# Another order for the stages ahead of an expert stream, and query projections split in halves between its sums

## What was changed

The order ahead of the stream: V is projected right behind Q and the first tile of K; the other tiles of K and all of the gate G are put between the steps of retention. The two halves of the last projection's weights trade places in the ring, and so do the slots that lie in them. Of virtual tile 0, two groups of four (`HERE`) stay on VectorE and two go to TensorE. The PSUM banks are set apart for the sums from `ffn_t` of tile 3 on, no longer from tile 0 on. Since engines now empty banks in another order than `PLAN`, that order is written out (`EMPTY_ORDER`). In the stream a later head's query of eight matmuls is cut in two fours, one behind each group of sums; ScalarE copies it one group later.

```diff
-WEIGHT_ORDER = [S_A, S_B, S_Q, S_K, S_G, S_V, S_OUT, S_OUT + 1]
+WEIGHT_ORDER = [S_A, S_B, S_Q, S_K, S_V, S_G, S_OUT + 1, S_OUT]
+HERE = 2
...
-    order += glu(S_A, *late) + glu(S_B, *late) + rows(S_Q, *range(TILES)) + rows(S_K, *range(TILES)) + rows(S_G, 0)
-    order += blocks("ln_mean") + rows(S_G, 1) + blocks("ln_var") + rows(S_G, 2, 3, SAMPLE)
-    order += rows(S_V, 0) + head(0) + rows(S_V, 1) + scores(0) + head(1) + out(0) + rows(S_V, 2) + scores(1) + back(0)
-    order += mix(0, 0) + out(1) + head(2) + mix(0, 1) + scores(2) + back(1) + rows(S_V, 3) + turn("ffn_t", 0)
-    order += query(0) + keys(0) + out(2) + head(3) + rows(S_V, SAMPLE) + scores(3) + mix(1, 0) + back(2) + mix(1, 1)
-    order += out(3) + head(4) + scores(4) + turn("ffn_t", 1) + query(1) + keys(1) + back(3) + out(4) + mix(2, 0)
-    order += back(4) + mix(2, 1) + mix(3, 0) + turn("ffn_t", 2) + query(2) + mix(3, 1)
-    order += keys(2) + mix(4, 0) + turn("ffn_t", 3) + query(3) + mix(4, 1) + keys(3)
-    return order + turn("ffn_t", 4) + query(4) + sums(1, 0) + keys(4) + sums(1, 1)
+    order += glu(S_A, *late) + glu(S_B, *late) + rows(S_Q, *range(TILES)) + rows(S_K, 0) + rows(S_V, *range(TILES))
+    order += blocks("ln_mean") + rows(S_G, 0) + blocks("ln_var") + head(0) + rows(S_K, 1) + scores(0) + rows(S_K, 2)
+    order += out(0) + rows(S_K, 3) + back(0) + rows(S_K, SAMPLE) + mix(0, 0) + rows(S_G, 1) + head(1) + mix(0, 1)
+    order += scores(1) + rows(S_G, 2) + turn("ffn_t", 0) + out(1) + query(0) + head(2) + keys(0) + rows(S_G, 3)
+    order += back(1) + scores(2) + rows(S_G, SAMPLE) + mix(1, 0) + out(2) + mix(1, 1) + head(3) + back(2) + scores(3)
+    order += mix(2, 0) + out(3) + turn("ffn_t", 1) + head(4) + query(1) + back(3) + scores(4) + keys(1) + mix(2, 1)
+    order += out(4) + mix(3, 0) + back(4) + mix(3, 1) + mix(4, 0) + turn("ffn_t", 2) + mix(4, 1) + query(2)
+    order += turn("ffn_t", 3) + keys(2) + sums(0, 2) + query(3) + sums(0, 3) + keys(3) + turn("ffn_t", 4)
+    return order + query(4) + sums(1, 0) + keys(4) + sums(1, 1)
...
-FIRST_SUM = JOB[("ffn_t", 0, 0)]
+FIRST_SUM = JOB[("ffn_t", 3, 0)]
...
-PLACE = [6, 7, 4, 5, 8, 9, 10, 0, 1, 2, 3]
+PLACE = [6, 7, 4, 5, 8, 9, 10, 2, 3, 0, 1]
...
             mixed_root(0)
+            retention_root(1)
+            decayed_keys(2)
             pool.wait_ge(s_idx, 1)
             pool.wait_ge(s_pe, JOB[("ret_yT", 1)] + 1)
             gathers(0, 0, 2)
+            pool.wait_ge(s_pe, JOB[("qkvg", S_G, SAMPLE)] + 1)
+            gathers(0, 2, 4)
             retention_root(2)
             decayed_keys(3)
-            pool.wait_ge(s_pe, JOB[("qkvg", S_V, SAMPLE)] + 1)
-            gathers(0, 2, 4)
...
-                    return {0: {1: lambda: later_query(head + 1, 0), 3: lambda: later_query(head + 1, 1)},
-                            1: {1: lambda: later_query(head + 1, 2), 3: lambda: later_scores(head + 1)}}.get(m, {})
+                    return {0: {2: lambda: later_query(head + 1, 0)},
+                            1: {0: lambda: later_query(head + 1, 1), 2: lambda: later_query(head + 1, 2),
+                                3: lambda: later_scores(head + 1)}}.get(m, {})
...
             top_second(1)
-            mix_add(2, 0)
+            mix_add(3, 0)
             top_sums(1)
-            mix_add(2, 1)
-
-            gate_scales(0)
-            weigh(0, 0)
-            mix_add(3, 0)
+            weigh(0, 1)
+            mix_add(3, 1)
             peer_norm(2)
-            mix_add(3, 1)
-            sum_here(0)
-            weigh(0, 1)
+            mix_add(4, 0)
+            sum_here(1)
+            peer_norm(3)
+            mix_add(4, 1)
+            peer_norm(4)
+            weigh(0, 2)
             first_scores(2)
+            weigh(0, 3)
             top_first(2)
-            mix_add(4, 0)
-            peer_norm(3)
-            weigh(0, 2)
-            sum_here(1)
             top_second(2)
-            mix_add(4, 1)
-            top_sums(2)
-            weigh(0, 3)
-            sum_here(2)
-            peer_norm(4)
-            first_scores(3)
...
-                    for k in range(KD):
+                    for k in range(part * KD // 2, (part + 1) * KD // 2):
                         last = mm(out, weights[:, k, i * KEYS:(i + 1) * KEYS], hT[:, k, 0:SEQ], start=k == 0,
                                   stop=k == KD - 1)
...
-                    return {0: lambda: later_query(head + 1, 0), 2: lambda: later_query(head + 1, 1)}
+                    return {g: lambda g=g: later_query(head + 1, g // 2, g % 2) for g in range(GROUPS)}
                 if m == 1:
-                    return {0: lambda: later_query(head + 1, 2), 2: lambda: later_scores(head + 1)}
+                    return {0: lambda: later_query(head + 1, 2, 0), 1: lambda: later_query(head + 1, 2, 1),
+                            2: lambda: later_scores(head + 1)}
```

More of the change, by code:

```diff
@@ L154, in plan, with named @@
     order += turn("norm_t", SAMPLE) + glu(S_A, (0, 1), (1, 1)) + glu(S_B, (0, 0), (0, 1), (1, 0), (1, 1))
-    order += glu(S_A, *late) + glu(S_B, *late) + rows(S_Q, *range(TILES)) + rows(S_K, *range(TILES)) + rows(S_G, 0)
-    order += blocks("ln_mean") + rows(S_G, 1) + blocks("ln_var") + rows(S_G, 2, 3, SAMPLE)
-    order += rows(S_V, 0) + head(0) + rows(S_V, 1) + scores(0) + head(1) + out(0) + rows(S_V, 2) + scores(1) + back(0)
-    order += mix(0, 0) + out(1) + head(2) + mix(0, 1) + scores(2) + back(1) + rows(S_V, 3) + turn("ffn_t", 0)
-    order += query(0) + keys(0) + out(2) + head(3) + rows(S_V, SAMPLE) + scores(3) + mix(1, 0) + back(2) + mix(1, 1)
-    order += out(3) + head(4) + scores(4) + turn("ffn_t", 1) + query(1) + keys(1) + back(3) + out(4) + mix(2, 0)
-    order += back(4) + mix(2, 1) + mix(3, 0) + turn("ffn_t", 2) + query(2) + mix(3, 1)
-    order += keys(2) + mix(4, 0) + turn("ffn_t", 3) + query(3) + mix(4, 1) + keys(3)
-    return order + turn("ffn_t", 4) + query(4) + sums(1, 0) + keys(4) + sums(1, 1)
+    order += glu(S_A, *late) + glu(S_B, *late) + rows(S_Q, *range(TILES)) + rows(S_K, 0) + rows(S_V, *range(TILES))
[7 more added lines that the diff above has]
+    return order + query(4) + sums(1, 0) + keys(4) + sums(1, 1)
+def named(text):
+    return [tuple(int(p) if p.isdigit() else p for p in word.split(".")) for word in text.split()]
 PLAN = plan()
@@ L171 @@
 JOB = {name: n for n, name in enumerate(JOBS)}
-EMPTIED = {name: sum(BY[other[0]] == BY[name[0]] for other in JOBS[:n + 1]) for name, n in JOB.items()}
+EMPTY_ORDER = {"dve": named("""
+norm_t.0.0 norm_t.0.1 norm_t.1.0 norm_t.1.1 norm_t.2.0 norm_t.2.1 norm_t.3.0 norm_t.3.1 norm_t.4.0 norm_t.4.1
+ln_mean.0 ln_mean.1 ln_var.0 ln_var.1 ret_scores.0 ret_out.0 ret_state.0 mix_out.0.0 ret_scores.1 mix_out.0.1
+ret_out.1 ret_state.1 scores.0 ret_scores.2 mix_out.1.0 ret_out.2 ret_state.2 mix_out.1.1 ret_scores.3 mix_out.2.0
+ret_out.3 ret_state.3 ret_scores.4 mix_out.2.1 scores.1 ret_out.4 ret_state.4 mix_out.3.0 mix_out.3.1 mix_out.4.0
+mix_out.4.1 scores.2 scores.3 scores.4
+"""), "act": named("""
+glu.4.0.0 glu.4.1.0 glu.4.0.1 glu.4.1.1 glu.5.0.0 glu.5.0.1 glu.5.1.0 glu.5.1.1 glu.4.2.0 glu.4.2.1 glu.4.3.0
+glu.4.3.1 glu.5.2.0 glu.5.2.1 glu.5.3.0 glu.5.3.1 qkvg.0.0 qkvg.0.1 qkvg.0.2 qkvg.0.3 qkvg.0.4 qkvg.1.0 qkvg.2.0
+qkvg.2.1 qkvg.2.2 qkvg.2.3 qkvg.2.4 qkvg.3.0 ret_qT.0 ret_kT.0 qkvg.1.1 qkvg.1.2 qkvg.1.3 ret_yT.0 qkvg.1.4 qkvg.3.1
+ret_qT.1 ret_kT.1 qkvg.3.2 ffn_t.0.0 ffn_t.0.1 query.0 ret_qT.2 ret_kT.2 qkvg.3.3 ret_yT.1 qkvg.3.4 ret_qT.3 ret_kT.3
+ret_yT.2 ffn_t.1.0 ffn_t.1.1 ret_qT.4 ret_kT.4 query.1 ret_yT.3 ret_yT.4 ffn_t.2.0 ffn_t.2.1 query.2 ffn_t.3.0
+ffn_t.3.1 query.3 ffn_t.4.0 ffn_t.4.1 query.4
+""")}
+EMPTIED = {name: n + 1 for order in EMPTY_ORDER.values() for n, name in enumerate(order)}
 BANKS = 8
@@ L381, in _ @@
             sp.wait_ge(s_pe, JOB[("glu", S_B, CT - 1, 1)] + 1)
+            weight_rows(S_V)
+            sp.wait_ge(s_pe, JOB[("qkvg", S_Q, SAMPLE)] + 1)
             weight_rows(S_G)
-            sp.wait_ge(s_pe, JOB[("qkvg", S_Q, SAMPLE)] + 1)
-            weight_rows(S_V)
             sp.wait_ge(s_u, 1)
@@ L387, in _ @@
             sp.dma_start(conv_sample, u[:, :, EXT - PAD:EXT]).then_inc(s_convout, 16)
-            sp.wait_ge(s_pe, JOB[("qkvg", S_K, SAMPLE)] + 1)
+            sp.wait_ge(s_pe, JOB[("qkvg", S_V, SAMPLE)] + 1)
             weight_rows(S_OUT)
@@ L392, in _ @@
             sp.dma_start(head_flat[0], head_weights[0]).then_inc(s_hw[0], 16)
-            sp.wait_ge(s_pe, JOB[("qkvg", S_G, SAMPLE)] + 1)
+            sp.wait_ge(s_pe, JOB[("qkvg", S_K, SAMPLE)] + 1)
             weight_rows(S_OUT + 1)
@@ L480, in _ @@
             decayed_keys(0)
-            for t in range(1, TILES):
-                rotary(t)
+            rotary(1)
             retention_root(0)
             decayed_keys(1)
-            retention_root(1)
-            decayed_keys(2)
+            for t in range(2, TILES):
+                rotary(t)
             def mixed_root(t):
@@ L543, in square_sum, with emptied @@
```

(215 more changed lines are left out.)

15 lines of the change are left out of this document (6 added, 9 removed).

## What the kernel has to compute

```python
def _token_mixers(h, ...):                     # h = RMSNorm(x)
    z = h @ w_in                               # columns q | k | v | gate g | conv a | conv b
    q = _rotary(heads(q), pos); k = _rotary(heads(k), pos) * 128 ** -0.5
    s_new, o = lax.scan(step, ret_state, (blocks of q, k, v))      # retention with decay
    y_ret = jax.nn.silu(g) * (normalised o) * ret_gn_gain
    y_conv = jax.nn.silu(layer_norm(depthwise_conv31(a * jax.nn.sigmoid(b))))
    return jnp.concatenate([y_ret, y_conv], -1) @ w_out

def block(xb):                                 # xb = RMSNorm(x + mixers)
    qry = (xb @ peer_query).reshape(P, PEER_HEADS, 2, PEER_KEY_DIM)
    scores = jnp.einsum('phsd,hsnd->phsn', qry, keys)
    top_s, top_i = lax.top_k(scores, PEER_TOPK)
    cand = top_s[:, :, 0, :, None] + top_s[:, :, 1, None, :]
    best_s, best_c = lax.top_k(cand.reshape(P, PEER_HEADS, -1), PEER_TOPK)
    expert = (ia * PEER_KEYS + ib)             # from best_c through top_i
    gate = jax.nn.softmax(best_s, axis=-1)
    u_rows = peer_down[expert]
    act = jax.nn.gelu(jnp.einsum('pd,ped->pe', xb, u_rows))
    return jnp.einsum('pe,ped->pd', gate * act, peer_up[expert])
```

## The kernel as it stood

| | before |
|---|---|
| median of 3 runs | 1781.42 us (1781.1 to 1783.23) |
| profiled execution, its own time | 1783.14 us |
| its span | 1781.3 us |
| TensorE busy | 1489.7 us (84%) |
| VectorE busy | 1183.2 us (66%) |
| GpSimd busy | 738.4 us (41%) |
| ScalarE busy | 503.7 us (28%) |
| DMA, mean over the span | 340 GB/s |
| chain of waits, by engine | PE 44%, DMA 40%, DVE 7%, ACT 4% |

### Its profile

How to read it: one execution, slowest core, us unless ns; L and a number is a source line. 1 busy time by engine, 2 the same in 40 slices (tenths; PEclk the granted TensorE clock), 3 DMA queues, 4 the chain that set the end, 5 groups by cost and what they waited for, 6 DMA issues and landing times.

```text
span 1781.3 us, 13942 instructions
## 1 busy us (share of the span) xinstructions
PE 1489.7 (84%) x3944; PEld 704.7 (40%) x3944; DVE 1183.2 (66%) x2554; ACT 503.7 (28%) x1587; POOL 738.4 (41%) x624
## 2 busy tenths in 40 slices
PE   6999977945979978987798889779887986787876
PEld 5744454523533533443344334334433442333322
DVE  2796742487477766667676777666766777776654
ACT  2102211122233332333233233333332333323241
POOL 1004502134254545444444545454544455454452
PEclk9999998976999989999899999899989999889999
DMA  5211203169899999999999999999999999999995
GB/s 223 83 62 74 71 1 118 59 273 396 318 422 421 421 421 422 419 407 421 421 387 423 421 418 409 422 421 421 422 421 421 382 423 421 422 421 421 421 421 238
DMA packets 84988, 606.02 MB, mean 340 GB/s; under 512 B 10896, under 2 KB 11152, under 8 KB 13232
## 3 DMA queue, kind: packets, MB, share of 16 engines
q0 software_dynamic: 78336, 570.46, 77.7%
q1 hardware_dynamic: 6576, 34.68, 5.1%
HBM read 601.84 MB, written 2.88 MB: 339 GB/s over the span
## 4 chain that ended last, share of the span: by engine, by line
PE 44%; DMA 40%; DVE 7%; ACT 4%; issue 3%; POOL 1%; ACTq 1%; DVEq 0%; SPq 0%; POOLq 0%
DMA arena<-experts,expert 39%; PE ps L1379 20%; PE ps L1248 11%; PE ps L1346 6%; DVE arena L1080 4%; PE ps L1241 3%; ACT weight L713 2%; ACT late L724 1%; PE ps L1318 1%; POOL arena L499 1%; DMA xs<-x_prompt 1%; PE ps L1230 1%; PE ps L1351 1%; ACT gl L710 1%; DVE xs L1089 1%
## 5 line engine op out<-in xcount | busy, mean ns | idle before, releaser
L1379 PE MATMUL ps<-arena,late 128*128 128x512 f32 x2112 | 1008.1, 635 | 206.5 <-ACT late L724 204.3
L499 POOL DMA_INDIRECT arena<-experts,expert x544 | 670.7, 1233 | 805.0 <-PE ps L1379 632.0
L1080 DVE CUSTOM_DVE_ANT_0 arena<-arena,hn 128x1024 f32<-128x1024 f32 x544 | 655.7, 1224 | 370.5 <-DMA arena<-experts,expert 364.0
L1379 PEld LDWEIGHTS ps<-arena,late 128*128 128x128 f32 x2112 | 419.5, 203 | 780.0 <-issue 596.9
L710 ACT ACTIVATE gl<-dots 128x4 f32<-128x4 f32 x136 | 27.9, 205 | 813.3 <-DVE dots L1080 813.3
L724 ACT ACTIVATE late<-cst,weight 128x128 f32<-128x128 f32 x528 | 168.7, 390 | 9.4 <-issue 0.3
L1248 PE MATMUL ps<-arena,hT 128*128 128x512 f32 (+1 forms) x320 | 142.4, 603 | 12.5 <-DVE hn L927 12.5
L713 ACT ACTIVATE weight<-gl,gate 128x1 f32<-128x1 f32 x544 | 115.7, 283 | 9.3
L1346 PE MATMUL ps<-hT,region_b 128*128 128x512 f32 x224 | 100.5, 602 | 9.7 <-issue 9.7
L842 DVE SCALAR_TENSOR_TENSOR region_b<-region_b,par 128x574 f32<-128x574 f32 x120 | 92.6, 813 | 4.5
L1248 PEld LDWEIGHTS ps<-arena,hT 128*128 128x128 f32 (+1 forms) x320 | 55.3, 175 | 95.6 <-issue 95.5
(11 more groups left out here) (133 smaller groups left out, 833.4 us busy)
## 6 DMA issues: line engine op xcount, KB each, us to landing
arena<-weights SPq DMA_DIRECT2D x8, 2048.0 KB, 8.6
region_b<-head_weights SPq DMA_DIRECT2D x8, 1152.0 KB, 9.5
arena<-experts,expert POOLq DMA_INDIRECT x544
xs<-x_prompt SPq DMA_DIRECT2D x4, 512.0 KB, 5.6
y_prompt<-xs SPq DMA_DIRECT2D x4, 512.0 KB, 2.8
cst<-consts SPq DMA_DIRECT2D x1, 836.0 KB, 21.6
hn<-gain_ffn SPq DMA_DIRECT2D x1, 512.0 KB, 5.8
region_b<-gain_ffn SPq DMA_DIRECT2D x1, 512.0 KB, 3.6
```

Source lines behind the costliest of these rows:

```text
L499: pool.indirect_dma_start(rows_of(n), None, experts, bass.IndirectOffsetOnAxis(ap=expert[:, vt % BUFS, k:k + 1], axis=0))\
L1080: last = v.tensor_tensor_reduce(out=rows_of(n)[:, 0:D], in0=rows_of(n)[:, 0:D], in1=hn[:, tile_of(vt)], scale=1.0, scalar=0.0, op0=ALU.mul ...
L1379: last = mm(ps[:, 2 * (vt % 2) + half, :], diag[:, n % DIAGS, :], rows_of(n)[:, D + half * SEC:D + (half + 1) * SEC], start=k == 0, stop=k ...
```

## Forecast, written ahead of the run

The prediction took the gathers to bound the kernel from about 490 us on; about 17 us from an earlier start plus 5 us in the stream made 22 us, so 1759 us, 1740 to 1777 in 8 of 10 cases.

## Measured

The edit saved 2.9% of the run time.

The changed kernel takes 1731.28 us (median of 4 runs, 1729.03 to 1732.69) against 1782.33 us of the kernel before, measured beside it: a ratio of 0.9713, 95% interval 0.9696 to 0.9730, so 51 us faster. The forecast was 1759 us, 22 us faster, in a range from 1740 to 1777. The direction was right, the size less than half, and the time lies under the range.

The account below looks back on a forecast made before the run.

Parts of the forecast that it names:

- the right sign: Whole kernel: faster by over 0.2% with chance 0.82, within 0.2% with 0.06, slower with 0.12.
- what bounds the kernel: From about 490 us on: bound by gathers, 544 of 2.49 us each at 421 GB/s, 1355 us in all.
- the sum of the start: Ahead of the stream: first TensorE wait gone, half of VectorE's 10.2 us, last projection moved ahead; about 17 us.
- TensorE's three longest waits: Ahead of the stream, TensorE waiting for VectorE: 12.51, 7.47 and 20.75 us; only the first, 12.5 us, counted as gone.
- the move of the sample's last projection ahead of two queries: Ahead of the stream: the projection that frees the slots moves earlier; named within the 17 us, without its own size.
- 5 us for the eight additions taken off VectorE: Ahead of the stream: eight of sixteen additions leave VectorE, 10.2 us, for about 6.9 us of TensorE matmuls; half counted.
- the forecast's way to the other side: Before the stream: TensorE's tile 0 sums hold eight slots some 15 us longer, about 1796 us; slower overall had chance 0.12.
- 5 us for the halves: In the stream, at heads' changes: four low slices lose 10.5 us together; halved queries win back half, 5 us.

## Review

### Why the prediction had the right sign and less than half the size

**The main cause.** The changed kernel is 51 us faster because TensorE gets through the work ahead of the stream earlier: the sample's last projection, which frees the last slots of the weight ring, ends at 333.2 us instead of 385.2, and the 14th gather goes out 52.0 us earlier. From there on the gathers move 417 GB/s (mean from 480 to 1700 us) in both kernels, and the spans differ by 50.4 us. The chain of waits runs from this projection to that gather in both kernels. The trace accounts for most of the 52 us. TensorE's waits between 200 us and the end of that projection were 32.6 us in all before and 4.0 after (28.6). Another 12.1 us are work that stood ahead of it and now stands behind: the queries of tiles 2 and 3 (3.84 and 5.64 us), the transposes of tile 3 (1.97) and the scores of tile 2 (0.61). A swap of two steps on VectorE in the first 60 us gives 5.1 of TensorE's busy time there. These make 45.8; some 5 of the last 6 us are TensorE's clock. The projection of eight matmuls that followed the 12.51 us wait took 9.97 us, where one of the same shape takes 7.05 in the changed kernel; tile 1's transposes behind a wait of 2.65 us took 1.97 where they now take 1.04, and its query took 5.26 where it now takes 3.84. The mean granted clock over the projection behind the 12.51 us wait was 0.70 of full speed, so for part of it the clock stood at the lower of its two levels, 1.2 GHz. The windows show the same waits gone, with the granted clock in the third column from the right; before, then after:

```profile
250.00:300.00 50.00, 36.57 (x160) 20.46 (x160) 16.90 (x62) 5.38 (x15) 8.12 (x11) 0.86 0.29 105
...
250.00:300.00 50.00, 49.57 (x229) 28.85 (x228) 22.77 (x64) 10.06 (x29) 10.48 (x14) 1.00 0.35 126
```

The Trainium skill says in "TensorE: Matmul & The Clock Gate" (Part 1: The HAM clock gate) that the array runs at 1.2 GHz when it has been idle and at 2.4 GHz when busy. The trace agrees: with TensorE busy 36.57 of 50 us the mean grant was 0.86, with 49.57 of 50 us it was 1.00.

**Right: what bounds the kernel.** The forecast held that the stream of gathers is limited by transfer, so that a gain can come only from how early it is full and from its slices of low rate. With whole or halved queries, in the old order or the new, it moves 417 GB/s. In "DMA: Bandwidth & Descriptors" (Where 436 GB/s comes from) the Trainium skill gives 435.2 GB/s as the ceiling of the 16 SBUF ports. The fullest slices here show 422 to 423, below it.

**Wrong: the sum of the start, 17 us forecast, 51 measured.** This is the step that failed. The forecast read TensorE's three longest waits, 12.51, 7.47 and 20.75 us, and credited the first alone; all three went. Those of 12.51 and 7.47 us stood ahead of the projection that frees the last slots. The one of 20.75 us stood behind it, and hung on it: VectorE normalised the sample at 405.30 us, after the dots and sums of tile 0 that waited until 398.65 us for the rows of the 16th gather, sent at 388.00. And the forecast named the move of the sample's last projection ahead of two queries but added nothing of its own for it. With that projection put back the kernel took 1753.91 us, so its place is worth 22 us in the new order. Rows of the kernel before could have priced it: the 12.1 us of work and the 7.47 us wait that stood ahead of its second half make 19.5 us, an estimate. In the run with the projection put back it stood in TensorE's queue behind two transposes that wait for VectorE's normalisation, 8.17 and 7.47 us. Whether those 22 us come from the ring's slots alone or also from VectorE, whose queue holds the additions of the same projection ahead of tile 0's third group of dots, was not separated: in that run the 14th gather goes out 29.5 us later and that group of dots starts 28.9 us later, at 368.57 instead of 339.64 us.

**Wrong: 5 us for the eight additions taken off VectorE.** The forecast put their price on TensorE at 6.9 us, but eight slots are two groups, 13.73 us at the rate of the stream; in the changed kernel they took 8.96 and 8.64 us. With all sixteen back on VectorE the kernel took 1727.94 us, no slower than 1731.28. That TensorE's sums of tile 0 might hold slots and make the kernel slower, the forecast's way to the other side, did not come about.

**Wrong: 5 us for the halves.** The forecast expected a query cut in two halves between the groups of sums to win back half of a loss in the stream. Four slices short of 421 GB/s were read as TensorE's lateness behind a whole query. With whole queries in the changed kernel the time was 1729.45 us (ratio 0.9688, 0.9675 to 0.9702), not above that with halves (0.9713, 0.9696 to 0.9730). The low slices came back, at 396 to 401 GB/s, but with halves the loss is spread over more slices at 406 to 417, and the mean is 417 either way. Why the spread slices fall short while the DMA engines show as busy (from 1340 to 1380 us a share of 1.00 at 402 to 403 GB/s) stays open. So 10 of the 22 us forecast were credited to parts that gained nothing, and the right sign rests on the start of the stream alone.

**Missed: the opening.** A swap of two steps on VectorE in the first 60 us (tile 2's transposes are taken over before tile 3 is normalised), part of the change but in no term of the sum, keeps TensorE busy 5 us longer there; undone alone, the kernel took 1736.5 us, 5 us more, and every gather up to the 20th went out about 6 us later. The intervals of the two times overlap (ratios to the kernel before 0.9735, 0.9717 to 0.9753, and 0.9713, 0.9696 to 0.9730); it is the trace that shows the difference.

**The parts do not add.** The early projection alone, in the old order, gave 5 us of its 22 (1777.41 against 1782.18 us), since the slots of tile 0's first gathers were still freed by VectorE at 356 us. In the new order VectorE's dots and sums of tile 0's first four experts could be put back to a later place, which sent the 8th gather out 8.8 us later, at no cost (1731.44 us). What is left, about 51 - 22 - 5 = 24 us, is put down to the new order of the projections and retention steps by subtraction only: as the parts do not add, the size is rough, and the rest of the change (the orders of ScalarE and GpSimd, the PSUM banks set apart later) lies in it too. None of this was run by itself. The trace bears it out as far as this: tile 0's experts are known 17.2 us earlier, of which the opening gives 5.9, and the first of the three waits is filled with projections.

### What to carry to other kernels

When a transfer-bound stream follows a compute phase, find the last instruction that frees its buffers and price everything that stands ahead of it in its engine's queue, waits included; 52 us there came back as 50 at the end of this kernel. List every gate that the stream's start passes: here opening one alone was worth little more than the distance to the next, so a part tried alone (5 us) and the same part undone alone (22 us) differ. A dip in a rate is a loss only if the mean falls: halved queries changed the shape of the dips and left the mean at 417 GB/s.

### What the runs showed of the hardware

Idle time on TensorE was paid twice: after a wait of 12.51 us a projection took 9.97 us at a mean grant of 0.70, where one of the same shape takes 7.05 at 1.00. In the run with the sample's last projection put back, a query behind a wait of 8.17 us took 6.12 us at a grant of 0.61, where in the changed kernel, behind work without a wait, it takes 3.84 at 1.00. A gather that reuses a slot waited in GpSimd's queue for 18 us, and the gathers behind it left at intervals of 1.3 to 2.3 us once it went (355.99, then three more up to 360.95 us in the run with the early projection alone).
